# The even layer's attention in another order, and a buffer of its own for the last half of the output projection's weights

### What does this kernel compute?

```python
def second_block(x, w_in_even, idx_k_norm, w_in_odd, w_o, rel_bias, attn_norm, ffn_norm,
              w_up, conv_w, conv_b, w_down, final_norm):
    ...
    for layer in range(DEPTH):
        h = rmsnorm(x, attn_norm[layer])
        if layer % 2 == 0:
            j = layer // 2
            qa, ka, va, qb, kb, vb, qi, ki, wi = split_cols(h @ w_in_even[j], sizes_even)
            ...
            o_a = jnp.swapaxes(moba_attention(qa, ka, va, table_a), 1, 2)
            ...
            o_b = dsa_attention(qb, kb, vb,
                                qi.reshape(B, S, IDX_HEADS, IDX_DIM),
                                rmsnorm(ki, idx_k_norm[j]),
                                wi * (IDX_HEADS ** -0.5),
                                table_b)
            mixed = jnp.concatenate([o_a, o_b], axis=2).reshape(B, S, mix)
        else:
            ...
            o_c = dilated_mixture(qc, kc, vc, table_c)
            mixed = jnp.swapaxes(o_c, 1, 2).reshape(B, S, mix)
        x = x + mixed @ w_o[layer]
        h = rmsnorm(x, ffn_norm[layer])
        x = x + conv_ffn(h, w_up[layer], conv_w[layer], conv_b[layer], w_down[layer])
    return rmsnorm(x, final_norm)
```

### What was edited?

In the even layer the order of the attention's steps is another one on TensorE, ScalarE and VectorE. TensorE's scores wait for the scores of the unit before to be read (`scores_taken`) in place of its maxima (`logits_done`), in both layers. ScalarE has one more exponential, of one element, ahead of the first ones. In both layers the high part of the output projection's last half goes to a buffer of its own, in the arena, and its copy and subtraction are issued within the attention stage.

```diff
--- before.py
+++ after.py
@@ -158,6 +158,7 @@
 
         return m + 2
 
+    own_home = {phases[f"o{l}"]["u0"] + AHEAD: f"{name}" for l, name in enumerate(("even", "odd"))}
     late = [u for l in range(L1) for u in range(phases[f"out{l}"]["u0"], phases[f"out{l}"]["u0"] + AHEAD)]
 
 
@@ -228,8 +229,13 @@
         mix_lo = split_part("mix_lo", "mix", 0, KT, S)
         hi_T = split_part("hi_T", "lg", 0, KT, S)
         w_hi = split_part("w_hi", "arena", 6656, AHEAD, HALF)
+        w_hi_last = split_part("w_hi_last", "arena", 0, HALF)
         mix_hi_woven = split_part("mix_hi_woven", "arena", 4096, KT, S)
         act_both = split_part("act_both", "arena", 0, 12800 + FT * S)
+
+        def hi_part(u, size):
+
+            return w_hi_last[:, 0:size] if u in own_home else w_hi[:, u % AHEAD, 0:size]
 
         act_lo, act_hi = [act_both[:, at:at + FT * S].rearrange("p (k n) -> p k n", k=FT) for at in (0, 12800)]
 
@@ -672,7 +678,7 @@
             def split_half(u, cols):
 
                 n, at, size, _ = halves[u]
-                hi = w_hi[:, u % AHEAD, 0:size].rearrange("p (k n) -> p k n", n=cols)
+                hi = hi_part(u, size).rearrange("p (k n) -> p k n", n=cols)
                 lo = w_lo[:, n % SLOTS, at:at + size].rearrange("p (k n) -> p k n", n=cols)
                 return hi, lo
 
@@ -828,7 +834,7 @@
             def scores(u):
                 U = units[u]
                 if U["bank"] == 2:
-                    pe.wait_ge(logits_done, u)
+                    pe.wait_ge(scores_taken, u)
                 else:
                     first = stages["hybrid0"][0] if u < stages["hybrid0"][1] else stages["hybrid1"][0]
                     if u:
@@ -1394,46 +1400,47 @@
                 scores(u0 + 1)
                 transposes(u0)
                 columns_half(11, 19)
+                values(u0)
                 taken(19)
                 pe.wait_ge(k_scaled, 3)
                 scores(u0 + 2)
-                values(u0)
+                columns_half(12, 21)
                 transposes(u0 + 1)
-                columns_half(12, 21)
                 scores(u0 + 3)
+                tokens_half(13, 23, 0)
                 values(u0 + 1)
                 transposes(u0 + 2)
-                tokens_half(13, 23, 0)
-                values(u0 + 2)
-                transposes(u0 + 3)
                 taken(23)
                 pe.wait_ge(k_scaled, 4)
                 scores(u0 + 4)
                 tokens_half(14, 23, 1)
-                values(u0 + 3)
+                values(u0 + 2)
+                transposes(u0 + 3)
                 scores(u0 + 5)
                 columns_half(15, 25)
+                values(u0 + 3)
                 transposes(u0 + 4)
                 columns_half(16, 27)
+                transposes(u0 + 5)
                 values(u0 + 4)
-                transposes(u0 + 5)
 
                 pe.wait_ge(gemm_freed, phases["o0"]["t0"])
                 pe.wait_ge(k_scaled, 5)
                 scores(u0 + 6)
                 pe.wait_ge(mix_ready, mixed + 1)
-                out_part(0, 0, 0, 4)
+                out_part(0, 0, 0, 4, (0,))
+                scores(u0 + 7)
+                out_part(0, 0, 0, 4, (1,))
                 values(u0 + 5)
-                scores(u0 + 7)
                 out_part(0, 1, 0, 4, (0,))
+                pe.wait_ge(scores_taken, u0 + 8)
+                out_part(0, 1, 0, 4, (1,))
                 transposes(u0 + 6)
+                out_part(0, 2, 0, 4, (0,))
+                values(u0 + 6)
                 pe.wait_ge(mix_ready, mixed + 2)
                 out_part(0, 0, 4, 6)
-                out_part(0, 1, 4, 6, (0,))
-                values(u0 + 6)
-                pe.wait_ge(logits_done, u0 + 8)
-                out_part(0, 1, 0, 6, (1,))
-                out_part(0, 2, 0, 4, (0,))
+                out_part(0, 1, 4, 6)
                 transposes(u0 + 7)
                 out_part(0, 2, 4, 6, (0,))
                 values(u0 + 7)
@@ -1582,18 +1589,20 @@
 
             def high(u, turn=None, late_now=False):
 
-                if u >= len(halves) or u in unsplit or (u in late and not late_now):
+                if u >= len(halves) or u in unsplit or ((u in late or u in own_home) and not late_now):
                     return
                 n, at, size, _ = halves[u]
                 slot, arrived = n % SLOTS, 16 * (n // SLOTS + 1)
                 if at == 0:
 
                     act.wait_ge(slot_in[slot], arrived if turn is None else turn * 16 + arrived)
-                if u >= AHEAD:
+                if u in own_home:
+                    act.wait_ge(scores_ready, stages[own_home[u]][0] + 4)
+                elif u >= AHEAD:
 
                     used = halves[u - AHEAD * (2 if u - AHEAD in unsplit else 1)][3]
                     act.wait_ge(gemm_ready, used if turn is None else turn * (4 * SLOTS) + used)
-                nc.scalar.activation(w_hi[:, u % AHEAD, 0:size], ring[:, slot, at:at + size], ACT.Copy)\
+                nc.scalar.activation(hi_part(u, size), ring[:, slot, at:at + size], ACT.Copy)\
                     .then_inc(w_hi_ready, 3 if u + 1 in unsplit else 1)
 
             def first_high(u, piece):
@@ -1993,24 +2002,27 @@
                 tokens_taken("even", 8, h0 + 8, 5, 0)
                 index_relu(6)
                 index_relu(7)
+                nc.scalar.activation(esink[:, 0, 0:1], const("eps"), ACT.Exp)
                 columns(10, 9, (2, 3))
                 exps(u0)
                 columns(12, 10, (6, 7))
+                copy_pt(u0)
                 exps(u0 + 1)
-                copy_pt(u0)
                 columns(14, 11, (8, 9))
                 exps(u0 + 2)
+                columns(16, 12, (12, 13))
                 copy_pt(u0 + 1)
-                columns(16, 12, (12, 13))
                 exps(u0 + 3)
+                high(h0 + 13 + AHEAD)
                 copy_pt(u0 + 2)
-                high(h0 + 13 + AHEAD)
-                copy_pt(u0 + 3)
                 exps(u0 + 4)
                 tokens_taken("even", 18, h0 + 14, 5, 1)
+                copy_pt(u0 + 3)
+                take("even", 20, qk2[:, 10, :], bank[:, WOVEN[(5 + 20) % 3], 0:S])
                 exps(u0 + 5)
+                take("even", 21, qk2[:, 11, :], bank[:, WOVEN[(5 + 21) % 3], 0:S])
+                high(h0 + 15 + AHEAD)
                 mix_high_woven(slice(0, 4), u0 + 4)
-                columns(20, 15, (10, 11))
                 copy_pt(u0 + 4)
                 columns(22, 16, (14, 15))
                 copy_pt(u0 + 5)
@@ -2018,6 +2030,7 @@
                 mix_high_woven(slice(4, 6), u0 + 6)
                 copy_pt(u0 + 6)
                 exps(u0 + 7)
+                high(phases["o0"]["u0"] + AHEAD, late_now=True)
                 copy_pt(u0 + 7)
                 act.dma_start(bias2[:, 1, :, :], skewed(1)).then_inc(bias_in, 16)
                 mix_high_woven(slice(6, KT), u0 + 8)
@@ -2060,6 +2073,7 @@
                 exps(u0 + 7)
                 copy_pt(u0 + 6)
                 mix_high_woven(slice(4, 6), u0 + 6)
+                high(phases["o1"]["u0"] + AHEAD, late_now=True)
                 copy_pt(u0 + 7)
                 mix_high_woven(slice(6, KT), u0 + 8)
 
@@ -2166,12 +2180,12 @@
 
             def low(u, turn=None, late_now=False):
 
-                if u >= len(halves) or u in unsplit or (u in late and not late_now):
+                if u >= len(halves) or u in unsplit or ((u in late or u in own_home) and not late_now):
                     return
                 n, at, size, _ = halves[u]
                 at = slice(at, at + size)
                 dve.wait_ge(w_hi_ready, u + 1 if turn is None else turn * (2 * SLOTS) + u + 1)
-                V.tensor_tensor(w_lo[:, n % SLOTS, at], ring[:, n % SLOTS, at], w_hi[:, u % AHEAD, 0:size].bitcast(F32),
+                V.tensor_tensor(w_lo[:, n % SLOTS, at], ring[:, n % SLOTS, at], hi_part(u, size).bitcast(F32),
                                 ALU.subtract).then_inc(w_lo_ready, 3 if u + 1 in unsplit else 1)
 
             def scale_tiles(name):
@@ -2774,48 +2788,50 @@
                 dve.wait_ge(bias_in, 16)
                 logits(u0)
                 highest(0, 0, 4)
+                recip(u0)
                 low(h0 + 9 + AHEAD)
-                recip(u0)
+                logits(u0 + 1)
                 highest(0, 4, 8)
-                low(h0 + 10 + AHEAD)
-                logits(u0 + 1)
-                highest(1, 0, 2)
                 recip(u0 + 1)
                 scale_keys(6, "even", 14)
+                low(h0 + 10 + AHEAD)
+                evac(u0)
+                logits(u0 + 2)
+                highest(1, 0, 2)
+                recip(u0 + 2)
                 low(h0 + 11 + AHEAD)
-                logits(u0 + 2)
-                evac(u0)
+                logits(u0 + 3)
+                scale_keys(12, "even", 18)
                 highest(1, 2, 4)
-                recip(u0 + 2)
+                recip(u0 + 3)
                 low(h0 + 12 + AHEAD)
-                logits(u0 + 3)
```

(21 more changed lines are left out.)

### What did one profiled run look like?

How to read it: one execution, slowest core, us unless ns; L and a number is a source line. 1 busy time by engine, 2 the same in 40 slices (tenths; PEclk the granted TensorE clock), 3 DMA queues, 4 the chain that set the end, 5 groups by cost and what they waited for, 6 DMA issues and landing times.

```text
span 1482.3 us, 28622 instructions
## 1 busy us (share of the span) xinstructions
PE 1438.5 (97%) x11986; PEld 1330.5 (90%) x11986; DVE 1005.0 (68%) x1376; ACT 784.3 (53%) x1314; POOL 293.4 (20%) x194
## 2 busy tenths in 40 slices
PE   7999999999999999999999989899999999999997
PEld 3997799999889878999988988799998998999986
DVE  1777558877776856775466886578876656587854
ACT  3774555443358546544344554565654456565542
POOL 0003105999900131194000001100000012000000
PEclk9999999999999999999999999999999999999999
DMA  9456776665634663564346533445435543355352
GB/s 385 183 214 257 279 237 242 255 249 200 250 145 163 250 258 115 211 244 177 147 180 220 223 115 115 135 185 189 174 118 203 220 168 118 127 191 194 136 186 77
DMA packets 31934, 286.51 MB, mean 193 GB/s; under 512 B 3079, under 2 KB 11559, under 8 KB 12488
## 3 DMA queue, kind: packets, MB, share of 16 engines
q1 hardware_dynamic: 27400, 265.88, 48.0%
q0 software_dynamic: 2304, 16.78, 3.0%
q10 hardware_dynamic: 2112, 2.15, 0.5%
HBM read 283.69 MB, written 7.39 MB: 196 GB/s over the span
## 4 chain that ended last, share of the span: by engine, by line
PE 54%; DVE 5%; ACT 2%; issue 2%; DMA 1%; POOL 0%; POOLq 0%; DVEq 0%; ACTq 0%
PE bank L686 11%; PE bank L687 11%; PE bank L688 11%; PE bank L1216 8%; PE bank L1217 4%; PE bank L1161 1%; ACT w_hi L1596 1%; PE bank L851 1%; DVE w_lo L2174 1%; PE bank L864 1%; PE bank L839 1%; PE bank L810 1%; DVE h L2132 1%; DMA ring<-even_in 1%; DVE arena L2224 1%
## 5 line engine op out<-in xcount | busy, mean ns | idle before, releaser
L2174 DVE TENSOR_TENSOR w_lo<-ring,w_hi 128x2048 fp32r<-128x2048 f32 (+3 forms) x215 | 481.3, 2248 | 157.6 <-ACT w_hi L1596 151.4
L686 PE MATMUL bank<-hi_T,w_hi 128*128 128x256 f32 x2040 | 583.4, 286 | 4.2 <-DVE h_lo L2159 1.7
L688 PE MATMUL bank<-hi_T,w_lo 128*128 128x256 f32 x2040 | 577.4, 283 | 0.0
L687 PE MATMUL bank<-h_lo,w_hi 128*128 128x256 f32 x1912 | 541.4, 283 | 0.0
L1596 ACT ACTIVATE w_hi<-ring 128x2048 fp32r<-128x2048 f32 (+3 forms) x215 | 370.5, 1725 | 240.2 <-PE bank L688 106.0
L686 PEld LDWEIGHTS bank<-hi_T,w_hi 128*128 128x128 f32 x2040 | 391.4, 192 | 9.8 <-issue 4.2
L688 PEld LDWEIGHTS bank<-hi_T,w_lo 128*128 128x128 f32 x2040 | 391.4, 192 | 0.0
L687 PEld LDWEIGHTS bank<-h_lo,w_hi 128*128 128x128 f32 x1912 | 367.0, 192 | 0.6 <-issue 0.2
L1216 PE MATMUL bank<-act_both,w_hi 128*128 128x512 f32 x672 | 238.1, 397 | 1.2 <-DVE w_lo L2174 1.2
L1217 PE MATMUL bank<-act_both,w_lo 128*128 128x256 f32 x672 | 188.4, 280 | 0.0
L1216 PEld LDWEIGHTS bank<-act_both,w_hi 128*128 128x128 f32 x672 | 126.2, 188 | 30.6 <-DVE w_lo L2174 1.6
(11 more groups left out here) (303 smaller groups left out, 1881.7 us busy)
## 6 DMA issues: line engine op xcount, KB each, us to landing
ring<-w_gu SPq DMA_DIRECT2D x22, 2048.0 KB, 8.5
ring<-w_dn SPq DMA_DIRECT2D x32, 1408.0 KB, 6.0
ring<-w_up SPq DMA_DIRECT2D x22, 2048.0 KB, 8.1
ring<-ada SPq DMA_DIRECT2D x16, 2048.0 KB, 8.7
ring<-w_mix SPq DMA_DIRECT2D x9, 2048.0 KB, 7.8
arena<-ada POOLq DMA_DIRECT2D x16, 1024.0 KB, 6.3
ring<-even_in SPq DMA_DIRECT2D x8, 2048.0 KB, 8.2
ring<-odd_in SPq DMA_DIRECT2D x6, 2048.0 KB, 8.1
```

Of the source, the lines that this page charges most:

```text
L686: nc.tensor.matmul(out, wh, xh, start=start, stop=False)
L687: nc.tensor.matmul(out, wh, xl, start=False, stop=False)
L688: return nc.tensor.matmul(out, wl, xh, start=False, stop=stop)
L2174: V.tensor_tensor(w_lo[:, n % SLOTS, at], ring[:, n % SLOTS, at], w_hi[:, u % AHEAD, 0:size].bitcast(F32), ALU.subtract).then_inc(w_lo_rea ...
```

### How fast was the old version?

| | |
|---|---|
| median of 3 runs | 1483.85 us (1483.48 to 1484.19) |
| profiled execution | 1484.09 us, span 1482.3 us |
| PE busy | 1438.5 us (97%) |
| PEld busy | 1330.5 us (90%) |
| DVE busy | 1005.0 us (68%) |
| ACT busy | 784.3 us (53%) |
| POOL busy | 293.4 us (20%) |

### What did the forecast say?

TensorE was taken to set the time, with gaps, in the even layer's attention: 9.9 us of waits plus 2.5 of clock, less 0.3 and 0.5, gave 11.6 us, so 1483.85 became 1472.2 us, range 1468.5 to 1478.

### Faster or slower?

Run time went down by 1.1%.

The changed kernel takes 1468.53 us (median of 4 runs, 1467.69 to 1468.84) against 1484.02 us for the kernel before, run beside it: a ratio of 0.9892, 95% interval 0.9877 to 0.9906, or 15.5 us less. The forecast was a gain of 11.6 us, and the fast end of its range (1468.5 us, from 1483.85) was a gain of 15.4 us, so the measured gain lies at that edge. The profiled execution took 1468.83 us, its span is 1467.0 us.

The account below looks back on a forecast made before the run.

Parts of the forecast that it names:

- 3.3 us wait for the scaled keys: Even layer's attention, TensorE before scores: scaling the keys ahead of the next low part on VectorE saves all 3.3 us.
- waits for GpSimd's probabilities: Even layer's attention, three waits of transposes, 3.3 us: earlier reciprocals and half a projection in between on TensorE save 2.5.
- wait behind the shared buffer: Output projection's last half, even layer: its high part no longer waits for a buffer, so the 1.6 us wait goes.
- smaller waits: TensorE in the even layer's attention: 2.5 of 3.9 us of smaller waits go through the new order.
- new waits: Deduction in the sum: 0.5 us of the gain given back to new waits.
- 0.3 us off for the odd layer: Odd layer gains nothing and may lose some 0.3 us, a 1.9 us copy now standing ahead of its last probabilities.
- clock term: Even layer's attention: granted clock 0.90 between 870 and 905 loses up to 3.5 us; 2.5 counted as gained.
- the way to a slower kernel: In-order ScalarE and VectorE wait for TensorE's later values; late low parts, three or so 5 us waits: 1487 us; slower 0.03.

### Why was the prediction right in direction and too small in size?

**The main cause of the 15.5 us.** TensorE, which sets the time, hardly stops any more in the even layer's attention: its idle time there falls from 12.1 to 1.6 us (10.6 us less), and the two stretches at half the clock behind its waits, which had cost 4.3 us, are gone. This comes from the new order on TensorE, VectorE and ScalarE together. With the order alone, without the buffer, the kernel took 1469.67 us; with TensorE's order put back 1485.04, with VectorE's put back 1486.63, with ScalarE's put back 1474.58, and with TensorE's new order alone (beside the buffer) 1488.51, against 1484.0 to 1484.4 for the kernel before. (The kernels with one order put back all have the buffer.) The buffer's share is a wait of 1.6 us, some 1.1 to 1.8 us of the time.

**The account.** The stage, from the scores of the first unit to the up projection, got 15.96 us shorter: 10.6 us of waits, 4.3 us that matmuls lost at half the clock, and 1.1 us that belongs to neither. Ten waits stood there and two are left; back to back, a projection's matmul starts 0.12 us behind the last one though its row is 0.28 us long, so each gap also drains about 0.16 us that is not counted as idle. Eight times that is 1.3 us, an estimate that fits the 1.1 us. The profiled spans differ by 15.3 us, less than the stage, since in the profile after the stage begins 0.83 us later; part of that is in the opening's waits for the first weights (5.3 us against 4.5).

**Waits, point by point.**
- The prediction took the whole 3.3 us wait for the scaled keys as saved, through VectorE's order. The wait is gone: keys ready at 881.9, asked for at 883.5. But the reason was half of the truth, in two ways. First, the prediction named the scaled keys alone. TensorE also waited there for ScalarE's copies of two tiles, which ended at 885.70 where the scaling ended at 885.66; they stood behind exponentials that waited for VectorE's maxima. By these rows, scaling the keys sooner would not have shortened the wait as long as the maxima stayed where they were (this was not run by itself). VectorE's new order gives both sooner. Second, the gain doesn't hang on this wait: with VectorE's and ScalarE's new order and TensorE's old one that wait was gone too, and the kernel took 1485.04 us: TensorE now waited 8.7 us for copies of probabilities that ScalarE had put behind other work.
- Of 3.3 us of waits for GpSimd's probabilities it took 2.5 as saved; 2.2 were, since one of 1.1 us is left.
- The wait behind the shared buffer, 1.6 us, was right: with the shared buffer back it came back as 1.6 us.
- Of 3.9 us of smaller waits it took 2.5 as saved; 3.5 were, and only 0.46 is left. It gave back 0.5 us to new waits; there are none.
- It took 0.3 us off for the odd layer, where a 1.9 us copy now stands ahead of the last probabilities. Nothing was lost there: the odd layer's first scores and the projection behind its attention both start 15.27 us earlier than before (1181.32 to 1166.05, 1293.70 to 1278.43).

In sum it counted 9.4 us of waits where 10.6 went.

**The failed step: the size of the clock term and of the small waits.** The prediction took 2.5 us for the clock, out of a bound of 3.5 us that it read from one stretch (870 to 905 at 0.90). It left out the second fall, though the next row of the kernel before says another 1.8 us at most (20 us at 0.91):

```profile
905.00:925.00 20.00, 17.32 (x142) 15.72 (x141) 13.46 (x22) 8.88 (x19) 3.29 (x2) 0.91 0.28 106
```

Measured, the two falls cost 2.8 and 1.5 us, 4.3 us in place of 2.5. The Trainium skill, in "TensorE: Matmul & The Clock Gate" under "What's actually happening", names two states of the clock gate, 4 of 8 pulses (1.2 GHz) and 8 of 8 (2.4 GHz), and says that it never showed 5, 6 or 7 of 8. This trace agrees, with 0.50 behind the wait and 1.00 after it, and a stretch at 0.90 is a mean of the two. The small waits were taken at 2.5 us less 0.5 given back, and 3.5 us went; the draining at each gap had no term in the sum at all. With 1.8 us of clock, 1.2 us of waits, 1.1 us of draining and 0.3 us in the odd layer missed, the forecast of 11.6 us becomes the stage's 16.0 us. (The 1.2 us of waits are the net of all rows above: 1.5 us more of small waits and new ones, 0.3 us less of those for GpSimd.)

**The slower side.** The prediction named as the way to a slower kernel that ScalarE and VectorE, which work strictly in order, wait for values that TensorE now gives later, with a time of 1487 us. In the changed kernel this doesn't happen. In the mixed kernels it does: 1488.51 us with only TensorE's order new, 1486.63 us with only VectorE's old. In the first of these VectorE stood idle 2.9 us for values that TensorE gives later, the maxima for unit 5 came 2.2 us later than in the kernel before, with ScalarE's exponentials and the copies that free TensorE's banks behind them, and TensorE stopped 4.2 us in the midst of a projection, where it had stopped 0.9 us. That the times are close to 1487 us is in part chance: it was worked out as three waits of 5 us behind late low parts, and the longest wait was 4.2 us, for a bank.

**What stays open.** Which single steps of each order carry the gain wasn't tried, beyond the key scaling for unit 2, which moved back by two places costs 3.7 us. Of the mixes of old and new orders, VectorE's new order alone and ScalarE's new order alone weren't tried. Nor was the early exponential that loads ScalarE's table tried by itself; it is left out in the kernels with ScalarE's old order, so whatever it is worth is part of their loss.

### What carries over to other kernels?

Where several engines, each working through its own list in order, hand work to each other, a wait is a property of all the orders together: before one engine's order is changed for the sake of its longest wait, ask for each step it moves when the others ask for it, and change them as a set. A part of such a change measured alone can show nothing or a loss (here 1485.0, 1486.6 and 1488.5 us) where the whole gains 15 us. Where a wait stands ahead of an instruction that asks for several things, look at when each of them was ready, not only at the last: here two were ready 0.04 us apart. And where the trace shows a granted clock below 1 behind a gap, price that gap from the rows at both levels, for every such stretch: here 10.6 us less of idle time made the stage 16.0 us shorter.

### What did the hardware show that I had not expected?

VectorE and GpSimd slow each other. VectorE's subtractions for the low parts (two inputs in SBUF) now run beside GpSimd's probabilities. VectorE's timeline in the changed kernel (start us, length us),

```profile
873.37 2.26 DVE L2188 TENSOR_TENSOR w_lo<-ring,w_hi 128x2048 fp32r<-128x2048 f32 x1
...
881.80 3.98 DVE L2188 TENSOR_TENSOR w_lo<-ring,w_hi 128x2048 fp32r<-128x2048 f32 x1
```

GpSimd's there,

```profile
873.60 2.93 POOL L2957 TENSOR_TENSOR arena<-arena,rec 128x512 f32<-128x512 f32 x1 [186.76 <-DVE rec L2266]
881.38 2.25 POOL L2957 TENSOR_TENSOR arena<-arena,rec 128x1024 f32<-128x1024 f32 x1 [4.85 <-DVE rec L2266]
```

and GpSimd's in the kernel before, where the first one ran beside the top-k:

```profile
874.97 1.04 POOL L2940 TENSOR_TENSOR arena<-arena,rec 128x512 f32<-128x512 f32 x1 [189.19 <-DVE rec L2252]
885.17 2.25 POOL L2940 TENSOR_TENSOR arena<-arena,rec 128x1024 f32<-128x1024 f32 x1 [9.16 <-DVE rec L2252]
```

At 873 the subtraction was there first and kept its 2.26 us, while the multiplication took 2.93 us instead of 1.04. At 881 the multiplication was there first and kept its 2.25 us, while the subtraction took 3.98 us. Both times the later one ended about when it would have, had it begun at the end of the other: 875.63 + 1.04 = 876.67 against 876.53, and 883.63 + 2.26 = 885.89 against 885.78. The Trainium skill, in "GPSIMD Engine Reference" under "Specifications", says that GpSimd shares its SBUF interfaces with VectorE and contends with its instructions that have two SBUF inputs; these rows agree. It is also why a wait for probabilities is left: the new order gives the reciprocal of unit 0 sooner, but the low part behind it then runs beside the multiplication, and TensorE's wait goes from 1.39 to 1.09 us only. At its former 1.04 us the multiplication would have ended at 874.6, ahead of the scores that TensorE computes before it asks (an estimate from these rows).

The clock fell behind a gap of 2.30 us between matmuls (with the key scaling moved back), and less was lost there than behind the 3.30 us gap of the kernel before (1.5 against 2.8 us). Behind gaps of 1.39 us (before) and 1.09 us (after) at the start of the stage, and behind one of 2.18 us with TensorE's old order (until 893.37), the granted clock stayed at 1.00.
